# Key heads scaled on GpSimd, a search with fewer steps, row loads issued from ScalarE, and rotary tables made between the query tiles

### What is the reference?

```python
h = rms_norm(x, g_mix)
q = rotary(rms_norm(q.reshape(B, S, ATTN_HEADS, HEAD_DIM), q_norm_g), positions)
k = rotary(rms_norm(k.reshape(B, S, ATTN_HEADS, HEAD_DIM), k_norm_g), positions)
qi = rotary(qi.reshape(B, S, IDX_HEADS, IDX_DIM), positions)
ki = rotary(ki[:, :, None, :], positions)[:, :, 0]
# dsa_attention, per block of 128 queries
dots = jnp.einsum('bqhd,bsd->bqhs', qi_b, ki)
score = jnp.einsum('bqhs,bqh->bqs', jax.nn.relu(dots), wi_b)
score = jnp.where(causal, score, -jnp.inf)
_, idx = lax.top_k(score, k_sel)          # k_sel = 256
# softmax of q.k over the selected keys, times v
```

### What does the change do?

The four large table chunks are computed between the query tiles rather than all at first, with a load of ScalarE's trigonometric table and back around each, and their stores, like those of the queries, are placed behind the loads of the own rows. In the second stage the row loads (x_all) are issued by ScalarE rather than SyncE. The scaling of the six key heads leaves VectorE; GpSimd does it as two products over 128 x 768 ahead of its rotation. The bisection keeps the middle of the interval rather than its lower end, with the interval widths worked out once per block, so that a pass has 3 operations rather than 4 on VectorE (4 rather than 5 in the last window). The lower bound of the search, for all blocks but the first, is the smallest of 256 maxima over parts of the unmasked columns instead of a minimum over all columns.

```diff
--- before.py
+++ after.py
@@ -277,15 +277,16 @@
         for t, s_ in ((identf, ident_d), (gmix, gmix_d), (gmixT, gmixT_d), (gq, gq_d), (gk, gk_d)):
             sp.dma_start(out=t[:], in_=s_[:, :]).then_inc(d_cb, 16)
         load(1)
-        for c in range(1, NCH):
-            store_tab(c)
-        for n in range(NB + 1):
+
+        for n in range(NB + 2):
+            if n + 2 < NB:
+                load(n + 2)
             if n < NB:
                 store_h(n)
-                if n + 2 < NB:
-                    load(n + 2)
-            if 1 <= n <= NS:
-                store_q(n - 1)
+            if 2 <= n <= NS + 1:
+                store_q(n - 2)
+            if n % 2 == 0 and 1 <= n // 2 < NCH:
+                store_tab(n // 2)
         for b in range(2):
             sp.wait_ge(d_hT[b], 16 * len(range(b, NB, 2)))
             sp.wait_ge(d_q[b], 32 * len(range(b, NS, 2)))
@@ -403,8 +404,7 @@
             ac.activation(out=dst[:, 0:nt, 0:64], in_=dst[:, 0:nt, 0:64], func=AF.Sin, bias=HALF_PI, scale=-1.0).then_inc(a_sin, 1)
 
         ac.preload_act_table_set("trig_and_small")
-        for c in range(NCH):
-            sines(c)
+        sines(0)
         ac.preload_act_table_set("natural_log_exp_and_others")
         ac.wait_ge(v_cb, 4)
         ac.wait_ge(d_cb, 16 * 5)
@@ -422,6 +422,10 @@
                 evict(n)
             if 1 <= n <= NS:
                 out(n - 1)
+            if n % 2 == 1 and n // 2 + 1 < NCH:
+                ac.preload_act_table_set("trig_and_small")
+                sines(n // 2 + 1)
+                ac.preload_act_table_set("natural_log_exp_and_others")
 
     def b_dve(dv):
         dv.memset(b_ss[:], 0.0).then_inc(v_cb, 1)
@@ -485,8 +489,7 @@
                 dv.wait_ge(d_q[g % 2], 32 * (g // 2))
             dv.tensor_copy(qist[g % 2][:], psQi[:, 0:512]).then_inc(v_qi, 1)
 
-        for c in range(NCH):
-            angles(c)
+        angles(0)
         dv.wait_ge(d_cb, 16 * 5)
         dv.tensor_copy(identb[:], identf[:]).then_inc(v_cb, 1)
         norm(0)
@@ -501,6 +504,8 @@
                 heads(n)
             if 1 <= n <= NS:
                 out(n - 1)
+            if n % 2 == 0 and n // 2 + 1 < NCH:
+                angles(n // 2 + 1)
 
     def b_pe(pe):
         def trans(g):
@@ -601,8 +606,11 @@
     s_k = sb(stC, "s_k", [128, NT, 6])
     s_kv = sb(stC, "s_kv", [128, 6])
     s_kf = sb(stC, "s_kf", [128, 6])
+    cm = nc.alloc_sbuf_tensor_at("s_cm", [128, 257], F32, offset=SB_END - 8192 + 2048)
     hi0 = sb(stC, "hi0", [128, 1])
-    m1 = sb(stC, "m1", [128, 3])
+    m1 = sb(stC, "m1", [128, 2])
+    pw = sb(stC, "pw", [128, NITER])
+    wt = sb(stC, "wt", [128, NITER])
     lo = sb(stC, "lo", [128, 1])
     w0 = sb(stC, "w0", [128, 1])
     mid = sb(stC, "mid", [128, 1])
...
@@ -712,23 +719,18 @@
         return range(NITER * (w - first) // (8 - first), NITER * (w - first + 1) // (8 - first))
 
     def th_steps(s):
-        return (12 if s else 10) + (5 if SHARE[s] else 4) * NITER
+        return (10 if s else 12) + (4 if SHARE[s] else 3) * NITER
 
     def th0(s):
         return sum(th_steps(q) for q in range(s))
 
     def th_setup(s):
-        return th_steps(s) - (5 if SHARE[s] else 4) * NITER
+        return th_steps(s) - (4 if SHARE[s] else 3) * NITER
 
     def ac_sp(sp):
-        def load_x(n):
-            if n:
-                sp.wait_ge(a_x2, 3 * (n - 1) + 1)
-            sp.dma_start(out=xf[:], in_=x_all[n * 128:(n + 1) * 128, :]).then_inc(d_xf, 16)
-
         def load_tab(m):
             if m >= 2:
-                sp.wait_ge(g_kr, 10 * 4 * (m - 1))
+                sp.wait_ge(g_kr, 12 * 4 * (m - 1))
             sp.dma_start(out=tab[m % 2][:].rearrange("p t c -> p (t c)"), in_=tab_scr[:, m * 4 * TABW:(m + 1) * 4 * TABW]).then_inc(d_tab[m % 2], 16)
 
         def load_qi(s):
@@ -751,19 +753,14 @@
             sp.dma_start(out=KTp[i % NKV][:].rearrange("p h t -> p (h t)"), in_=KT_scr[j]).then_inc(d_kv[i % NKV], 16)
             sp.dma_start(out=Vp[i % NKV][:].rearrange("p t h c -> p (t h c)"), in_=V_scr[j]).then_inc(d_kv[i % NKV], 16)
 
-        load_x(0)
         load_tab(0)
         load_tab(1)
-        load_x(1)
-        load_x(2)
         groups = [(q, j) for q in range(NS) for j in range(4 * (q + 1))]
         begun = 0
         for n in range(NSTEP):
             s = window(n)
             for cg in range(4):
                 if cg == 2:
-                    if n + 3 < NT:
-                        load_x(n + 3)
                     if n % 4 == 2 and 2 <= n // 4 + 1 < NT // 4:
                         load_tab(n // 4 + 1)
                     if n in [w0s(q) - 2 for q in range(NS)]:
@@ -794,15 +791,18 @@
             gp.dma_start(out=xT[n % 2][:].rearrange("p k t -> p (k t)"), in_=xT_all[n]).then_inc(d_xT[n % 2], 16)
 
         def rotate(n):
-            b, at = n % 2, 10 * n
+            b, at = n % 2, 12 * n
             K, Q = Ksb[b], kif[b]
             m = n // 4
             C, Sn = tab[m % 2][:, n % 4, 0:64], tab[m % 2][:, n % 4, 64:128]
             C2, S2 = (x.rearrange("p (d a) -> p d a", a=2)[:, :, 0] for x in (C, Sn))
-            gp.wait_ge(v_kn, n + 1)
+            gp.wait_ge(a_ks, 3 * n + 3)
+            gp.tensor_tensor(out=K[:], in0=K[:], in1=s_kf[:].unsqueeze(2).to_broadcast([128, 6, 128]), op=ALU.mult).then_inc(g_kr, 1)
+            gp.wait_ge(g_kr, at + 1)
+            gp.tensor_tensor(out=K[:], in0=K[:], in1=gk[:].unsqueeze(1).to_broadcast([128, 6, 128]), op=ALU.mult).then_inc(g_kr, 1)
+            at += 2
             gp.wait_ge(d_tab[m % 2], 16 * (m // 2 + 1))
-            if n >= 1:
-                gp.wait_ge(g_kr, at)
+            gp.wait_ge(g_kr, at)
             if n >= 2:
                 gp.wait_ge(t_tr, k_tr[n - 2] + 1)
             gp.tensor_tensor(out=k2[:, :, 0:64], in0=K[:, :, 64:128], in1=Sn.unsqueeze(1).to_broadcast([128, 6, 64]), op=ALU.mult).then_inc(g_kr, 1)
@@ -843,6 +843,11 @@
         gp.dma_start(out=Wxq, in_=w_xq[:, :, :]).then_inc(d_wxq, 16)
 
     def ac_act(ac):
+        def load_x(n):
+            if n:
+                ac.wait_ge(a_x2, 3 * (n - 1) + 1)
+            ac.dma_start(out=xf[:], in_=x_all[n * 128:(n + 1) * 128, :]).then_inc(d_xf, 16)
+
         def squares(n):
             ac.wait_ge(d_xf, 16 * (n + 1))
             ac.activation(out=ajunk[:, 0:D], in_=xf[:], func=AF.Square, accum_out=s_x[:, n:n + 1]).then_inc(a_x2, 1)
@@ -862,7 +867,7 @@
         def head_roots(n):
             ac.wait_ge(a_ks, 3 * n + 1)
             if n:
-                ac.wait_ge(v_kn, n)
+                ac.wait_ge(g_kr, 12 * (n - 1) + 1)
             ac.activation(out=s_kv[:], in_=s_k[:, n, :], func=AF.Ln, bias=EPS, scale=1.0 / 128).then_inc(a_ks, 1)
             ac.wait_ge(a_ks, 3 * n + 2)
             ac.activation(out=s_kf[:], in_=s_kv[:], func=AF.Exp, scale=-0.5).then_inc(a_ks, 1)
@@ -875,7 +880,7 @@
             if cg == 0:
                 ac.wait_ge(a_x2, 3 * n + 3)
                 if n >= 2:
-                    ac.wait_ge(g_kr, 10 * (n - 2) + 10)
+                    ac.wait_ge(g_kr, 12 * (n - 2) + 12)
                 ac.activation(out=Ksb[b][:, 0:3, :], in_=src[:, 0:384].rearrange("p (h d) -> p h d", h=3), func=AF.Copy, scale=rs).then_inc(a_ev, 1)
             if cg == 1:
                 ac.activation(out=Ksb[b][:, 3:6, :], in_=src[:, 0:384].rearrange("p (h d) -> p h d", h=3), func=AF.Copy, scale=rs).then_inc(a_ev, 1)
@@ -941,15 +946,18 @@
 
         def count(s, it):
             L, nA = 1024 * (s + 1), SHARE[s]
-            ac.wait_ge(v_th, th0(s) + th_setup(s) + 5 * it + 1)
+            ac.wait_ge(v_th, th0(s) + th_setup(s) + 4 * it)
             ac.activation(out=ajunk[:, 0:nA], in_=sm[:, L - nA:L], func=AF.Sign, bias=mid[:, 0:1], scale=-1.0,
                           accum_out=cntA[:, it:it + 1]).then_inc(a_cn, 1)
 
-        ac.wait_ge(v_c0, 4)
+        load_x(0)
+        ac.wait_ge(v_c0, 5)
         ac.preload_act_table_set("natural_log_exp_and_others")
         squares(0)
+        load_x(1)
         root(0)
         squares(1)
+        load_x(2)
         root(1)
         for n in range(NSTEP):
             s = window(n)
@@ -967,6 +975,8 @@
                     squares(n + 2)
                 if cg == 3 and n + 2 < NT:
                     root(n + 2)
+                    if n + 3 < NT:
+                        load_x(n + 3)
                 if cg == 3 and n < NT and n % 2 == 1:
                     store_values(n // 2)
                 if cg == 1 and 0 <= n - LAG < NT and (n - LAG) % 2 == 1:
@@ -989,14 +999,10 @@
         dv.memset(s_k[:], 0.0).then_inc(v_c0, 1)
         dv.memset(cntA[:], 0.0).then_inc(v_c0, 1)
         dv.memset(zero[:], 0.0).then_inc(v_c0, 1)
-        dv.wait_ge(v_c0, 4)
-
-        def heads(n):
-            b = n % 2
-            dv.wait_ge(a_ks, 3 * n + 3)
-            for h in range(6):
-                m = dv.scalar_tensor_tensor(out=Ksb[b][:, h, :], in0=Ksb[b][:, h, :], scalar=s_kf[:, h:h + 1], in1=gk[:], op0=ALU.mult, op1=ALU.mult)
-            m.then_inc(v_kn, 1)
```

(70 more changed lines are left out.)

### What did one profiled run look like?

One profiled execution on the slowest core, in us unless ns is written; L12 is line 12 of the kernel. 1 busy time (PEld: TensorE's weight loads), 2 busy tenths in 40 slices (PEclk: granted clock), 3 DMA queues, 4 the chain that ended last, 5 costly groups with the idle time before them and its releaser, 6 DMA issues. The chain is left out here.

```text
span 3775.6 us, 51069 instructions; the slowest of 8 cores (3709.9 to 3775.6 us)
## 1 busy us (share of the span) xinstructions
PE 2731.6 (72%) x16417; PEld 1510.6 (40%) x16417; DVE 1784.4 (47%) x2329; ACT 1327.3 (35%) x3220; POOL 844.9 (22%) x1116
## 2 busy tenths in 40 slices
PE   1549998666776867745354548499897984888898
PEld 1325555433343444433343224244343552444444
DVE  4321687758697797898940114022121223222333
ACT  3446666353644545535663232011111110111111
POOL 0446654414242133120000000001010002212232
PEclk9769999878888888876677858799998876899999
DMA  6556668959888596694358939889997425899810
GB/s 172 160 142 167 169 195 192 175 140 177 193 173 198 124 204 170 154 199 113 108 178 223 131 73 133 112 132 134 141 149 135 185 78 188 297 312 306 316 34 1
DMA packets 157985, 621.49 MB, mean 165 GB/s; under 512 B 55360, under 2 KB 68288, under 8 KB 130496
## 3 DMA queue, kind: packets, MB, share of 16 engines
q0 software_dynamic: 51248, 245.49, 39.6%
q1 hardware_dynamic: 97264, 347.18, 28.3%
q10 hardware_dynamic: 9216, 25.56, 1.7%
HBM read 860.00 MB, written 198.05 MB: 280 GB/s over the span
## 5 line engine op out<-in xcount | busy, mean ns | idle before, releaser
L1126 PE MATMUL p_psA<-s_R,s_xT 128*128 128x384 bf16 (+1 forms) x4096 | 796.2, 354 | 63.6 <-DMA s_xT<-xT_all 61.0
L1062 DVE TENSOR_SCALAR_CACHE_REDUCE s_cjunk<-s_sm,s_mid 128x1024 uint8<-128x1024 f32 (+7 forms) x144 | 673.8, 4679 | 19.0 <-DVE s_mid L1060 1.5
L1126 PEld LDWEIGHTS p_psA<-s_R,s_xT 128*128 128x128 bf16 x4096 | 415.7, 104 | 381.2 <-issue 144.4
L1643 PE MATMUL p_psGa<-s_hT,s_R 128*128 128x512 bf16 x1536 | 340.8, 382 | 68.6 <-PEq L1589 56.5
L1197 PE MATMUL p_psO<-s_Vp,s_pT 128*128 128x132 bf16 x1728 | 213.2, 237 | 226.1 <-ACT s_pT L933 225.4
L2268 PE MATMUL p_psG<-s_Wb,s_xgT 128*128 128x512 bf16 x1408 | 313.9, 381 | 1.9 <-DVE s_xgT L2207 1.4
L933 ACT ACTIVATE s_pT<-p_psS 128x384 bf16<-128x384 f32 x576 | 265.9, 486 | 113.2 <-PE p_psS L1188 102.1
L1185 PE MATMUL p_psS<-s_identb,s_mb 128*128 128x384 bf16 x576 | 206.4, 358 | 70.6 <-DMA s_Vp<-V_scr 63.2
L1643 PEld LDWEIGHTS p_psGa<-s_hT,s_R 128*128 128x128 bf16 x1536 | 150.9, 98 | 254.1 <-issue 75.9
L1197 PEld LDWEIGHTS p_psO<-s_Vp,s_pT 128*128 128x128 bf16 x1728 | 134.3, 106 | 235.4 <-issue 234.7
L1688 DVE TENSOR_TENSOR s_macc<-s_sg,p_psBr 128x512 f32<-128x512 f32 x32 | 22.0, 688 | 410.2 <-PE p_psBr L1651 410.2
(11 more groups left out here) (306 smaller groups left out, 3880.0 us busy)
## 6 DMA issues: line engine op xcount, KB each, us to landing
W_scr<-w_exp POOLq DMA_DIRECT2D x64, 1536.0 KB, 23.1
s_xf<-x_all SPq DMA_DIRECT2D x64, 1024.0 KB, 7.6
s_Wb<-W_scr SPq DMA_DIRECT2D x16, 4096.0 KB
s_Vp<-V_scr SPq DMA_DIRECT2D x144, 396.0 KB, 6.7
s_KTp<-KT_scr SPq DMA_DIRECT2D x144, 384.0 KB, 5.2
s_xT<-xT_all POOLq DMA_DIRECT2D x64, 512.0 KB, 10.4
s_Wb<-W_scr SPq DMA_DIRECT2D x16, 2048.0 KB
s_R<-w_g POOLq DMA_DIRECT2D x16, 1536.0 KB, 17.0
```

The costliest lines, as they stand in the source:

```text
L1062: dv.tensor_scalar(cjunk[:, 0:L - nA], sm[:, 0:L - nA], mid[:, 0:1], None, op0=ALU.is_ge, op1=ALU.add, accum_out=cnt[:, it:it + 1]).then_i ...
L1126: m = pe.matmul(psA[cg % 2][:, 0:w], lhsT=xT[n % 2][:, kc, :], rhs=WA[:, kc, c0:c0 + w], start=(kc == 0), stop=(kc == KC - 1))
L1643: t = pe.matmul(psGa[br][:, 0:w], lhsT=Wg_[wb][:, kc, br, :], rhs=hT[:, kc, o:o + w], start=(kc == 0), stop=(kc == KC - 1))
```

### What were the times without the change?

| | us |
|---|---|
| median of 3 runs | 3833.13 (3769.94 to 3969.82) |
| the profiled execution's own time | 3777.1 |
| its span (slowest core) | 3775.6 |
| spans of the 8 cores | 3709.9 to 3775.6 |
| PE busy | 2731.6 (72%) |
| DVE busy | 1784.4 (47%) |
| ACT busy | 1327.3 (35%) |
| POOL busy | 844.9 (22%) |

### What was predicted before the run?

The prediction took the query stage's idle TensorE and VectorE in the late windows as the limits. It summed 45 + 90 + 30 - 35 = 130 us off the profiled 3777, about 3650 us, range 3585 to 3745.

### What happened to the run time?

The edit saved 2.8% of the run time.

The changed kernel took 3671.31 us (median of 4 runs) against 3803.14 us (median of 4), and the ratio to the kernel before is 0.9724, 95% interval 0.9681 to 0.9768: faster by 2.8%. The two medians also hold runs in which a whole die ran at a lower clock; the ratio leaves them out. The profiled execution took 3669.52 us, the one before 3777.1 us.

What follows compares the result with a forecast made beforehand.

Steps and rivals of the forecast that it cites:

- the query stage: Stage before the key projections, where TensorE idles 66 us and then works under half the time: about 45 us less.
- the late windows: Key and attention stage: VectorE sets the pace of five late windows; 15 to 22 us less each, about 90 us.
- the inputs: Second stage: GpSimd issues projection inputs on time and row loads no longer stand behind key loads: 30 us less.
- GpSimd's charge: Two more GpSimd products, about 1.83 us per tile, lengthen its chain, and transfers are already dense: 35 us more.
- an earlier start: Query stage: only the small table chunk stays before the first norm; 20 of TensorE's first 66 idle us are saved.
- loads ahead of stores: Query stage: each row load is issued ahead of the stores, saving another 25 us.
- the 0.33 us forecast: Search: each of 18 passes loses one small step, 0.21 us plus its gap, about 6 us per window.
- The rival of the prediction: GpSimd's added 234 us falls between projection and next input load; every tile late, about 3880 us; slower by over 2%: 0.06.

### Why was the prediction right in its sum and wrong in its parts?

Lengths and starts of stretches below are means over the 8 cores of one profiled execution of each kernel; waits and busy times are those of its slowest core, unless said otherwise. The window of a block is the stretch in which its index scores, its search and its mask are made, while TensorE works on the attention of the block before.

**The sum.** Forecast were 130 us off the profiled 3777 us, about 3650 us; the profiled execution took 3669.5 us, 107.6 us less, and the ratio was 0.9724 (0.9681 to 0.9768). On the mean of the cores the span fell by 102.3 us: 59.4 before the first key projection, 52.2 in the five late windows and 9.8 behind the search, less 19.1 us that the first tiles and blocks 0 to 2 became longer. That the sum came out near is in part luck: against the forecast the query stage gave 14 us more, the late windows 38 less, the inputs 30 less, GpSimd's charge was 16 too high, and 9.8 us came from a part that the forecast had not counted.

**The main cause: the order of the row loads in the query stage.** The prediction gave this stage 45 us, 20 from an earlier start and 25 from loads ahead of stores. It lost 59.4 us, and the parts were the other way round. With the row loads put back behind the stores, and the query stores one step earlier as before, the first key projection started at 262.0 us, against 207.4 us in the changed kernel and 266.8 us before, and the mean span was 54.8 us longer. With the tables alone put back at the start, TensorE began 19 us later and the stage still ended at 208.9 us. The chain is visible in one wait: ScalarE waited 83.8 us for own rows before and 12.3 us after. Before, SyncE issued each load behind stores that themselves wait until the tile in work has been computed. What sets the length of a query tile once the rows are there was not isolated.

**The late windows, forecast 90 us, gave 52.2.** The prediction took VectorE as what sets the five windows of blocks 3 to 7 and counted its whole relief in each, 15 to 22 us. The step that failed is that it looked for no other limit just below. The mask has one buffer: VectorE may write the new one only as TensorE has read the old one in the attention of the block before. VectorE's idle time in front of the mask shows how far away that limit was (us, mean of the 8 cores):

| kernel | blocks 0 and 1 | 2 | 3 | 4 | 5 | 6 | 7 |
|---|---|---|---|---|---|---|---|
| before | 1.8 | 22.0 | 0.2 | 1.9 | 0.2 | 0.2 | 0.2 |
| after | 25.8 | 52.4 | 34.2 | 6.2 | 10.9 | 0.2 | 0.2 |
| after, with 9 search passes of 18 | 54.6 | 91.4 | 88.7 | 65.2 | 80.7 | 40.3 | 0.2 |

Before the change VectorE was thus the later of the two in all five late windows (but on one core in block 4, which waited 13.8 us), as the prediction said. The change shortened them by 10.5, 9.1, 3.3, 16.8 and 12.5 us. In blocks 3 to 5 TensorE then became the later one, and the rest of what VectorE had been relieved of turned into waiting; blocks 6 and 7 still go by VectorE. The run with 9 of the 18 passes left out shows the same: blocks 0 to 5 became no shorter (block 5: 235.2 us against 234.7), block 6 fell by 33.8 us and block 7 by 61.4 us. The reading that block 6 used VectorE for 225 of 267 us was right, but it says how busy VectorE is and not how much a window can give. In block 3 before the change, on the mean of the cores, VectorE was busy for only 155 of 206 us and waited 30.9 us for the scales of the key heads, so its busy share was no measure there either.

**The parts of it.** With the old search put back, blocks 4, 6 and 7 grew by 11.8, 12.8 and 13.3 us; with the key heads put back on VectorE, blocks 4 and 6 by 13.6 and 6.1 us. Block 4 needs both parts: either one undone brings it from 194.6 back to over 206 us. Block 3 kept 192.9 to 198.1 us whichever single part was undone, so its 10.5 us are put down to no part. The whole kernel's ratio went from 0.9724 to 0.9893 (0.9823 to 0.9963) with the old search and to 0.9785 (0.976 to 0.9809) with the heads back. The pass became 0.26 us shorter (8.66 to 8.40 us in block 6), near the 0.33 us forecast. VectorE's busy time fell by 139 us and not by 190.

**Timely inputs, forecast 30 us, gave nothing that can be seen.** GpSimd's 117.0 us of waiting for VectorE in front of an input load are gone, but its waiting for TensorE's projection rose from 391.8 to 538.5 us: the buffer was not free earlier. TensorE waited 45.6 us for this input against 61.0. With the row loads issued by SyncE again the mean span was the same to 0.3 us, while the ratio, 0.9756 (0.9723 to 0.9789), was 0.003 higher with overlapping intervals. So no worth of that part is shown, and some 12 us (0.003 of the span) are not ruled out.

**GpSimd's longer chain, charged 35 us.** The first tiles and blocks 0 to 2 took 19.1 us more. With the head products taken off GpSimd again, 9.4 of these came back (7.7 in the first stretch, 1.7 in block 2). The rest stays open. The two products took 1.48 and 1.83 us, so 212 us in all and not 234. The rival of the prediction, a late input in every tile, did not come, as a tile still held both products, but with little to spare: from 300 to 340 us GpSimd was busy for 37.2 us on the slowest core, against 27.4 before, and in the first ten tiles one input load followed another after 11.6 to 12.2 us, against 10.8 to 11.7 before and 10.8 to 11.4 with the products taken off again.

**What stays open.** The 9.8 us behind the search lie in a part that no line of the change touches; with the single parts undone it was 1807.8 to 1819.9 us long, against 1820.8 before and 1811.0 after, so most of it may be scatter between executions. In blocks 0 to 5 it was shown that the search doesn't end the window, but not by what the attention that ends it could be sped up.

### What carries over to other kernels?

Before an engine's saved time is counted for a row of similar windows, ask in each of them what would end it next, and how far below that lies: a busy share of 0.84 was a fair guide in one window, and a buffer held by another engine swallowed part of the gain in its neighbours, where relief of 15 to 22 us gave 3.3 to 10.5. A queue of transfers that mixes loads and stores is a program of its own: 54.6 us here hung on whether a load stands behind a store's wait, and 1.5 us on 19 us of work at the start. Where parts of a change can be undone singly, do it, as a sum can come out right with its terms exchanged.

### What did the runs show of the hardware?

Some of VectorE's operations took longer when a GpSimd operation ran beside them. On the slowest core the write of the mask took 735 to 775 ns before; after the change its median was 750 ns but its mean 1101 ns and its longest 2303 ns; with the heads put back on VectorE the mean was 748 ns.

```profile
L1095 DVE TENSOR_SCALAR s_mb<-s_sm,s_mid x36: 747/750/2303, 409.1 to 1846.2; 128x1024 bf16<-128x1024 f32 x36
```

(smallest, median and largest duration in ns.) The 288 mask writes of all 8 cores can be sorted by what GpSimd did meanwhile. Before the change none ran beside a product of GpSimd, and the longest of all took 823 ns. With the change, the 162 that ran beside no GpSimd operation took at most 755 ns, and the 31 that ran beside its second head product and the first product of its rotation took 2299 ns on the mean.

The effect is older than the change. The comparison at the end of a pass was, before, an operation on 128x1 with two tensor inputs; alone it took at most 163 ns, beside GpSimd's work up to 1708. Rewritten with one tensor input it took at most 158 ns whatever ran beside it. The last step of the pass, which still has two, then took its turn: median 220 ns (the old last step 159), longest 1885 ns, and 1770 ns on the slowest core with the heads back on VectorE. So the comparison's busy time fell from 50.8 to 22.2 us, but that of the last step rose from 31.8 to 57.7 us. The counting over 7168 columns took 7.68 us in both kernels.

The score sums of 512 columns, with two tensor inputs, took 851 ns on the mean before, 876 ns after and 818 ns with the heads put back. The Trainium skill, GPSIMD Engine Reference, section Specifications, says that GpSimd shares its SBUF interfaces with VectorE, with contention for VectorE instructions in a two-port mode or with two SBUF inputs; the trace agrees for the operations with two tensor inputs. The mask's write has one, and no run here shows its mode. VectorE's busy time fell by 51 us less than forecast, and part of this is 12.8 us in the mask alone (37.6 against 24.8).
